# Two more weight tiles over w_hi and w_lo, places from head 7's end on, and MLP chains ahead of splits

## The chip, the cores and the metric

The program runs on the 8 cores of one Trainium2 chip. Each core computes its own tokens with all weights, and nothing is exchanged while it runs. The metric is the device time of the slowest core in microseconds.

## The reference

One layer of a streaming encoder on 512 prompt frames and 32 sample frames, width 2048, all in float32: RMS norm, one input projection (7 x 1024 columns and 16 gate columns), a differential attention group (8 heads) and an mLSTM group (8 heads), one output projection with residual add, RMS norm, and an MLP with squared ReLU (hidden 8192) with residual add. For the samples the attention also runs over a cache of 1024 keys and values. Cut to what matters for this change:

```python
x = x + jnp.concatenate([att, ml], axis=-1) @ p['w_out']
hn = rms_norm(x, p['norm2_w'])
x = x + jnp.square(jax.nn.relu(hn @ p['w_up'])) @ p['w_down']
```

## The kernel before

**Work.** Each core owns 64 prompt tokens and, on four cores, 8 sample tokens: 96 columns or rows (W) with padding. To reach float32 accuracy on TensorE (PE), every matmul is three passes: each operand is split into a high part (a copy by ScalarE, ACT, to the PE's format) and a low part (the difference, by VectorE, DVE), and hi x hi, hi x lo and lo x hi are summed.

**Stage A** is the input projection for eight heads in turn. Weight tiles [128, 2048] come in quarters to `raw_a` and are split to `w_hi` and `w_lo`, each four quarters wide (so each as large as one whole tile). The attention and mLSTM work of head h - 1 is woven between the quarters of head h. The last quarter's end is `quarter_done` at A_QUARTERS.

**Stage B** takes 152 tiles b of 1 MB. The first 24 (MIX) are four tiles of cached keys, four of cached values and 16 row tiles of the output projection; then come 128 tiles of the MLP. Key and value tiles go to PE as they are (`sample_scores` L862, `sample_values` L891), and `direct_done` counts them. Row and MLP tiles are split in two halves (`split_rows`: ACT L1306 for hi, DVE L1784 for lo) and multiplied at L908: `project(i)` for i = 0 to 15, then `up(f)` and `down(f)` over 16 blocks f, 4 tiles each, in the order up(0), up(1), down(0), up(2), down(1) and so on. In all, 144 tiles are split; tile numbers i count them, with i = 16 the first of the MLP.

**Places for raw tiles.** `slots()` gives each tile b its place: `raw_a` (4 places), M (1), X (6), Z, G, N (2) and R, all laid over buffers of stage A that are free by then. SP issues the loads strictly in the order of b (`load`, L518 to L546); each first waits until its place is free. The first 12 tiles wait for stage A's own buffers. A later tile waits for its tenant before: for the PE's product where that was a key or value tile, for both low halves (`b_lo_ready`) where it was split. The first use of G waits for `h_ready` of all heads (head 7's last normalisation, DVE L1653), N for `att_mixed` (DVE L1816), R for `rstd2_ready`.

**Places for split halves.** Six half buffers serve in turn (`b_half`): FIVE, FIRST, two halves over `w_hi` and `w_lo`, FOUR, SECOND. The ACT copy of half h waits until PE has used half h - 6 (`b_used`). The split therefore runs up to three tiles ahead of PE (`AHEAD`).

**Order on ACT and DVE** is written out by hand. In the MLP both run, for each tile i, first the split of tile i + 3, then what block f needs at that tile: after the last tile of `up(f)` the relu (`relu_norm`, DVE L1849) and the square (ACT L1356); after PE's transposes of the hidden rows (`to_features`, L1012) the split of these to `hid_hi` (ACT L1363) and `hid_lo` (DVE L1853), which `down(f)` needs.

**The second norm** lies between: when `project(15)` is done, DVE adds the residual rows `x_res` (L1832) to give `x2`, PE transposes them (L984), ACT copies and scales them to `mix_hi` (L1347), DVE makes `mix_lo` (L1836), and `up(0)` starts. Splits of tiles 16 and 17 come before this on both engines, that of tile 18 after it. `x_res` is loaded from GpSimd's (POOL's) queue (L638), which waits for `sT_done` (PE L880).

## Time and profile before

| | us |
|---|---|
| median of 3 runs | 978.89 |
| lowest and highest | 978.49, 1055.33 |
| the profiled execution | 980.11 |
| its span (slowest core, core 5) | 978.3 |
| spans of the eight cores | 972.3 to 978.3 |
| PE busy in the span | 950.5 (97%) |
| DVE, ACT busy | 700.3, 576.7 |
| mean granted clock of PE | 0.998 to 1.000 on every core |

The span runs from the first to the last instruction of the core; the 1.8 us between it and the execution's time lie around the program. All times of the trace count from the span's start, on core 5. Stage A ends at 507 us, `project` at 594 us; the rest is the MLP.

### The profile page before, as it was taken

How to read it: one execution, taken by the hardware profiler on the slowest of the kernel's cores; microseconds unless marked ns; L12 is line 12 of the kernel's file. 1: busy time of each engine (PE TensorE's matmuls, PEld its weight loads, DVE VectorE, ACT ScalarE, POOL GpSimd, SP SyncE). 2: the span in 40 equal slices, each digit the busy share in tenths (PEclk: the TensorE clock that was granted, in tenths of full speed). 3: DMA queues.
4: the chain of work that ended last, by engine and by line, in shares of the span. 5: the costliest groups of instructions: out<-in, count | busy, mean ns of one | idle time of the engine just before them, and what ended most of it. 6: DMA issues, size and time to landing. Idle time of an engine off the chain costs nothing.

```text
span 978.3 us, 12217 instructions; the slowest of 8 cores (972.3 to 978.3 us)
## 1 busy us (share of the span) xinstructions
PE 950.5 (97%) x4577; PEld 726.8 (74%) x4577; DVE 700.3 (72%) x1070; ACT 576.7 (59%) x875; POOL 21.6 (2%) x54
## 2 busy tenths in 40 slices
PE   6999999999999999999999999999999999999997
PEld 6987788777778888888888666677676676666664
DVE  6987764676585555555466468898888887878776
ACT  7756645445545343434354468777777776666664
POOL 1010200000000000000000000000000000000000
PEclk9999999999999999999999999999999999999999
DMA  9887752756555232615288999999999999999993
GB/s 273 250 236 216 182 153 75 163 143 159 152 164 147 86 89 83 159 40 147 82 269 267 306 313 339 343 340 327 344 345 332 340 337 341 338 339 339 341 342 136
DMA packets 58523, 229.22 MB, mean 234 GB/s; under 512 B 6992, under 2 KB 7632, under 8 KB 39040
## 3 DMA queue, kind: packets, MB, share of 16 engines
q1 hardware_dynamic: 56928, 224.55, 72.0%
q0 software_dynamic: 1248, 3.67, 3.0%
q8 instruction: 36, 0.59, 0.2%
q10 hardware_dynamic: 288, 0.22, 0.1%
q14 instruction: 23, 0.19, 0.1%
HBM read 227.05 MB, written 1.37 MB: 233 GB/s over the span
## 4 chain that ended last, share of the span: by engine, by line
PE 73%; DMA 18%; DVE 5%; ACT 3%; issue 1%; POOL 0%; SPq 0%; ACTq 0%
PE psum L671 31%; PE psum L908 20%; PE psum L689 6%; DMA raw_g<-in_mlp 4%; DMA raw_m<-in_mlp 4%; DMA raw_r<-in_mlp 4%; DMA raw_n<-in_mlp 3%; DMA raw_x<-in_mlp 3%; PE psum L674 3%; PE psum L653 3%; PE psum L891 1%; PE psum L862 1%; DVE b_five_lo L1784 1%; ACT b_five_hi L1306 1%; PE psum L780 1%
## 5 line engine op out<-in xcount | busy, mean ns | idle before, releaser
L671 PE MATMUL psum<-x_parts,w_hi 128*128 128x512 f32 x896 | 280.0, 394 | 0.2 <-DVE k_T L1538 0.2
L1047 ACT ACTIVATE w_hi<-raw_a 128x512 fp32r<-128x512 f32 (+1 forms) x228 | 140.4, 623 | 204.4 <-PE psum L671 166.8
L1398 DVE TENSOR_TENSOR w_lo<-raw_a,w_hi 128x512 fp32r<-128x512 f32 (+1 forms) x228 | 153.8, 684 | 139.1 <-ACT w_hi L1047 138.7
L671 PEld LDWEIGHTS psum<-x_parts,w_hi 128*128 128x128 f32 x896 | 165.8, 188 | 33.3 <-DVE k_T L1538 0.4
L671 PE MATMUL psum<-x_parts,w_lo 128*128 128x512 f32 x448 | 175.0, 391 | 0.0
L671 PEld LDWEIGHTS psum<-x_parts,w_lo 128*128 128x128 f32 x448 | 84.1, 188 | 18.2
L1784 DVE TENSOR_TENSOR w_lo<-raw_x,w_hi 128x1024 fp32r<-128x1024 f32 x56 | 66.6, 1221 | 16.5 <-ACT w_hi L1306 15.6
L908 PE MATMUL psum<-b_first,mix_hi 128*96 128x512 f32 x212 | 66.3, 394 | 0.0
L1306 ACT ACTIVATE w_hi<-raw_x 128x1024 fp32r<-128x1024 f32 x56 | 57.3, 1053 | 12.7 <-PE psum L908 6.5
L908 PE MATMUL psum<-b_first,hid_hi 128*96 128x512 f32 x172 | 53.9, 394 | 1.0 <-DVE b_first L1867 1.0
L1784 DVE TENSOR_TENSOR b_four<-raw_a,b_four 128x1024 fp32r<-128x1024 f32 x27 | 33.0, 1222 | 16.9 <-ACT b_four L1306 16.6
L908 PEld LDWEIGHTS psum<-b_first,mix_hi 128*96 128x96 f32 x212 | 34.0, 161 | 14.8
L908 PE MATMUL psum<-w_hi,mix_hi 128*96 128x512 f32 x108 | 43.3, 401 | 0.4 <-DVE mix_lo L1836 0.4
L908 PE MATMUL psum<-w_hi,mix_lo 128*96 128x512 f32 x108 | 42.5, 394 | 0.0
L908 PE MATMUL psum<-w_lo,mix_hi 128*96 128x512 f32 x108 | 42.5, 394 | 0.0
L908 PE MATMUL psum<-b_first,mix_lo 128*96 128x512 f32 x106 | 41.7, 393 | 0.0
L689 PE MATMUL psum<-w_hi,mine_hi 128*96 128x512 f32 x96 | 38.4, 400 | 1.8 <-DVE w_lo L1398 1.5
L1784 DVE TENSOR_TENSOR b_first<-raw_a,b_first 128x1024 fp32r<-128x1024 f32 x31 | 37.8, 1219 | 0.6
L1306 ACT ACTIVATE b_four<-raw_a 128x1024 fp32r<-128x1024 f32 x27 | 28.5, 1055 | 16.2 <-DMA raw_a<-in_mlp 8.7
L689 PE MATMUL psum<-w_hi,mine_lo 128*96 128x512 f32 x96 | 37.9, 395 | 0.0
L908 PEld LDWEIGHTS psum<-b_first,hid_hi 128*96 128x96 f32 x172 | 27.6, 161 | 13.7 <-DVE b_first L1867 1.9
L689 PE MATMUL psum<-w_lo,mine_hi 128*96 128x512 f32 x96 | 37.7, 392 | 0.0
(363 smaller groups left out, 1860.5 us busy)
## 6 DMA issues: line engine op xcount, KB each, us to landing
raw_a<-in_proj SPq DMA_DIRECT2D x224, 256.0 KB, 5.0
raw_x<-in_mlp SPq DMA_DIRECT2D x49, 1024.0 KB, 32.5
raw_a<-in_mlp SPq DMA_DIRECT2D x35, 1024.0 KB, 32.8
raw_n<-in_mlp SPq DMA_DIRECT2D x18, 1024.0 KB, 32.6
raw_x<-in_core SPq DMA_DIRECT2D x12, 1024.0 KB, 10.2
raw_m<-in_mlp SPq DMA_DIRECT2D x9, 1024.0 KB, 32.7
raw_a<-in_core SPq DMA_DIRECT2D x8, 1024.0 KB, 7.4
raw_g<-in_mlp SPq DMA_DIRECT2D x8, 1024.0 KB, 31.8
```

Of the source, the lines that this page charges most:

```text
L653: last = nc.tensor.matmul(out[:, half, :], w[:, s % 4, i * m:(i + 1) * m], x[:, k, half * HB:(half + 1) * HB], start=k == 0 and n_ == 0, s ...
L671: last = nc.tensor.matmul(one_bank(u), stationary, x[:, k, 0:SEQ], start=start, stop=stop)
L674: last = nc.tensor.matmul(out[:, half, :], stationary, x[:, k, half * HB:(half + 1) * HB], start=start, stop=stop)
L689: last = nc.tensor.matmul(psum[0:W, 4, :], x[:, k, :], w[:, s % 4, :], start=k == 0 and n_ == 0, stop=k == KT - 1 and n_ == 2)
L780: nc.tensor.matmul(psum[:, 5, 0:W], mv_tok[:, c, 0:DK], dec[:, c, :], start=c == 0, stop=False)
L862: last = nc.tensor.matmul(psum[:, 4, 0:SAMPLE_KEYS], q_all[:, h, :], tile[:, h * SAMPLE_KEYS:(h + 1) * SAMPLE_KEYS], start=h == 0, stop=h ...
L891: last = nc.tensor.matmul(out, sT[:, c, :], tile[:, c * 2 * DK:(c + 1) * 2 * DK], start=c == 0, stop=False)
L908: last = nc.tensor.matmul(out, x, b_half(part, half)[:, cols], start=start and n_ == 0, stop=stop and n_ == 2)
L1047: nc.scalar.activation(w_hi[:, s % 4, 0:n_], raw_quarter(s)[:, 0:n_], ACT.Copy).then_inc(hi_ready, 1)
L1306: nc.scalar.activation(b_half(0, half), raw(b)[:, half % 2 * HALF:(half % 2 + 1) * HALF], ACT.Copy).then_inc(b_hi_ready, 1)
L1398: nc.vector.tensor_tensor(w_lo[:, s % 4, 0:n_], raw_quarter(s)[:, 0:n_], w_hi[:, s % 4, 0:n_].bitcast(f32), ALU.subtract).then_inc(lo_read ...
L1784: nc.vector.tensor_tensor(b_half(1, half), raw(b)[:, half % 2 * HALF:(half % 2 + 1) * HALF], b_half(0, half).bitcast(f32), ALU.subtract).t ...
```

## The change

It has five parts.

1. The bytes of `w_hi` and `w_lo` first hold two raw tiles (`raw_w`, W_SLOT): tiles 12 and 13, the last two value tiles, as soon as stage A's last quarter is done. These places are used once.
2. Until half 16, four half buffers serve in turn; from half 16 on six again, with the two over `w_hi` and `w_lo` first taken when the last value tile has been multiplied. A half waits for PE's use of the half that had its buffer before (`half_in_place_of`).
3. Places over head 7's buffers: G, a new one T (used once) and R (moved) all wait for `h_ready` of all heads and hold tiles 19, 20 and 21. `x_res` moves into the bytes of the first N place; so that N place is first used by tile 43, after `rstd2_ready`, and the second by tile 31. POOL's load of `x_res` waits for `att_mixed` instead of `sT_done`.
4. In the MLP, `square`, `hidden_high`, `relu_norm` and `hidden_low` come ahead of the split of tile i + 3.
5. Smaller moves: ACT splits tile 8's second half behind `attended()`, and `attended_rows(1)` comes ahead of both halves; the attention half of the mix is split in two parts (2 heads, 6 heads), with PE's waits to match; the split of tile 17 stands on DVE behind the residual add; the last tile's quarters count on other semaphores.

```diff
+N_SLOT, R_SLOT, W_SLOT, T_SLOT = Z_SLOT + 1, Z_SLOT + 3, Z_SLOT + 4, Z_SLOT + 6
...
-B_HALVES = 6
-AHEAD = B_HALVES // 2
-LATER = {18: G_SLOT, 29: N_SLOT, 30: N_SLOT + 1, 41: R_SLOT}
+AHEAD = 3
+FIVE, FIRST, HIGH_W, LOW_W, FOUR, SECOND = range(6)
+SIX_FROM = 16
+
+def half_buffers():
+    order, ring = [], deque([FIVE, FIRST, FOUR, SECOND])
+    for half in range(2 * B_SPLIT):
+        if half == SIX_FROM:
+            ring.extendleft((LOW_W, HIGH_W))
+        order.append(ring.popleft())
+        ring.append(order[-1])
+    return order
+
+HALF_IN = half_buffers()
+
+def half_in_place_of(half):
+    return max((e for e in range(half) if HALF_IN[e] == HALF_IN[half]), default=None)
+
+LATER = {19: G_SLOT, 20: T_SLOT, 21: R_SLOT, 31: N_SLOT + 1, 43: N_SLOT}
...
-    order = [Z_SLOT, M_SLOT, 2, 3, 1, X_SLOT, X_SLOT + 1, 0] + [X_SLOT + i for i in range(2, RING_X)]
-    ring = deque([M_SLOT, 2, 3, X_SLOT + 1, 1, 0, X_SLOT] + [X_SLOT + i for i in range(2, RING_X)])
+    order = [Z_SLOT, M_SLOT, 2, 3, 1, X_SLOT, X_SLOT + 1, 0] + [X_SLOT + i for i in range(2, RING_X)] + [W_SLOT, W_SLOT + 1]
+    ring = deque([M_SLOT, 2, 3, X_SLOT + 1, 1, X_SLOT, 0] + [X_SLOT + i for i in range(2, RING_X)])
...
-        ring.append(slot)
+        if slot != T_SLOT:
+            ring.append(slot)
...
+                elif b < FIRST_OF_ALL and slot >= W_SLOT:
+                    sp.wait_ge(quarter_done, A_QUARTERS)
...
-                    if slot == G_SLOT:
+                    if slot in (G_SLOT, T_SLOT, R_SLOT):
                         sp.wait_ge(h_ready, HEADS)
-                    elif slot == R_SLOT:
+                    elif slot == N_SLOT:
                         sp.wait_ge(rstd2_ready, 1)
...
-            pool.wait_ge(sT_done, 1)
+            pool.wait_ge(att_mixed, 1)
             pool.dma_start(x_res[:], x_out).then_inc(res_loaded, 16)
...
-            split_rows(8)
             attended_rows(1)
+            split_rows(8, (0,))
             attended()
+            split_rows(8, (1,))
...
-            for i in range(9, KT + AHEAD - 1):
+            for i in range(9, KT + AHEAD - 2):
                 split_rows(i)
+            split_rows(KT + AHEAD - 2)
...
             for i in range(KT, B_SPLIT):
-                if i + AHEAD < B_SPLIT - 1:
-                    split_rows(i + AHEAD)
                 for f in range(BLOCKS):
                     if i == KT + up_tile(f) + 3:
                         square(f)
                     if i == HIGH_AT[f]:
                         hidden_high(f)
+                if i + AHEAD < B_SPLIT - 1:
+                    split_rows(i + AHEAD)
...
-            split_mix(3, slice(0, HEADS))
-            for i in range(9, KT + AHEAD - 1):
+            split_mix(3, slice(0, 2))
+            split_mix(4, slice(2, HEADS))
+            for i in range(9, KT + AHEAD - 2):
                 split_rows(i)
...
                 nc.vector.tensor_tensor(x2[:, s], out_bank(g), x_res[:, s], ALU.add).then_inc(x2_ready, 1)
+            split_rows(KT + AHEAD - 2)
             for k in range(KT):
```

On DVE the loop of the MLP is turned round in the same way, with `relu_norm` and `hidden_low`.

## Rows read from the trace of the kernel before

**Rows 1.** Page, part 2: GB/s in 40 slices of 24.5 us

```profile
GB/s 273 250 236 216 182 153 75 163 143 159 152 164 147 86 89 83 159 40 147 82 269 267 306 313 339 343 340 327 344 345 332 340 337 341 338 339 339 341 342 136
```

**Rows 2.** Windows: busy of PE, PEld, DVE, ACT, POOL, PEclk, DMA share, GB/s

```profile
505.00:590.00 85.00, 84.94 (x413) 60.73 (x413) 53.40 (x74) 47.35 (x67) 0.53 (x1) 1.00 0.93 300
...
800.00:900.00 100.00, 94.06 (x410) 64.09 (x409) 78.57 (x72) 66.51 (x72) 0.00 (x0) 1.00 1.00 339
```

**Rows 3.** Waits of SP's queue, 505 to 590: total, times, longest

```profile
SPq L546 <- DVE b_first L1784: 27.5, 9, 7.3
...
SPq L546 <- PE psum L891: 26.3, 4, 10.1
```

**Rows 4.** Windows inside the first stretch, same columns

```profile
520.00:525.00 5.00, 5.00 (x28) 4.11 (x27) 4.69 (x9) 0.92 (x2) 0.00 (x0) 1.00 0.62 192
...
540.00:550.00 10.00, 10.00 (x47) 5.92 (x47) 7.07 (x7) 4.65 (x7) 0.53 (x1) 1.00 1.00 282
```

**Rows 5.** Chain of waits: start, duration, what

```profile
954.75 0.67 DVE relu L1849
...
955.44 0.64 ACT hid L1356
...
705.89 22.17 PE psum L908 x96
```

**Rows 6.** Waits of PE, 830 to the end: total, times, longest

```profile
PE psum L908 <- DVE hid_lo L1853: 5.1, 5, 1.4
...
PE psum L1012 <- ACT hid L1356: 1.5, 1, 1.5
...
PE psum L908 <- DVE b_first L1867: 1.0, 2, 0.7
```

**Rows 7.** Window of the MLP: PE busy, PEclk, DMA share, GB/s

```profile
615.07:974.99 359.92, 347.95 (x1527) 1.00 0.96 327
```

**Rows 8.** Timeline, PE and DVE: start, duration, instruction

```profile
506.90 0.40 PE L671 MATMUL psum<-x_parts,w_lo 128*128 128x512 f32 x1
...
516.07 3.65 PE L862 MATMUL psum<-raw_a,q_all 128*128 128x256 f32 x16
...
530.43 0.26 DVE L1653 TENSOR_TENSOR ah<-psum,dabs 128x96 f32<-128x96 f32 x1
```

**Rows 9.** Lines by form, 640 to 960: split halves

```profile
L1306 ACT ACTIVATE w_hi<-raw_x 128x1024 fp32r<-128x1024 f32 x44 | 45.1, 1054 | 12.1 <-DMA raw_x<-in_mlp 6.2 <-PE psum L908 5.8
...
L1784 DVE TENSOR_TENSOR w_lo<-raw_x,w_hi 128x1024 fp32r<-128x1024 f32 x44 | 52.5, 1221 | 9.5 <-ACT w_hi L1306 8.6
```

**Rows 10.** Timeline, PE: project(4) and (6), second sides; DVE: att_mixed

```profile
552.14 0.47 PE L908 MATMUL psum<-w_hi,mix_hi 128*96 128x512 f32 x1
...
567.17 0.71 PE L908 MATMUL psum<-b_first,mix_hi 128*96 128x512 f32 x2
...
569.63 0.28 DVE L1816 SCALAR_TENSOR_TENSOR mix<-ah,an 128x64 f32<-128x64 f32 x1 [6.41 <-ACT ah L1055]
```

**Rows 11.** Timeline, DVE and PE around the second norm

```profile
593.79 2.47 DVE L1832 TENSOR_TENSOR x<-psum,x_res 96x512 f32<-96x512 f32 x4
...
596.18 3.76 DVE L1836 SCALAR_TENSOR_TENSOR mix_lo<-psum,sm,mix_hi 128x96 fp32r<-128x96 f32 x16
...
597.22 0.47 PE L908 MATMUL psum<-w_hi,mix_hi 128*96 128x512 f32 x1 [0.36 <-DVE mix_lo L1836]
...
614.74 0.55 PE L1012 MATMUL psum<-ident,hid 96*128 96x96 f32 x4 [0.66 <-ACT hid L1356]
```

**Rows 12.** x_res's load and landing; its queue from 546 to 548; DVE then

```profile
L638 POOL DMA_DIRECT2D x_res<-in_res x1: 531/531/531, 541.7 to 541.7; - x1
...
DMA to landing us min/median/max: 11.7/11.7/11.7
...
q0 software_dynamic: 23, 0.19, 29.8%
...
546.41 1.22 DVE L1784 TENSOR_TENSOR b_five_lo<-raw_a,b_five_hi 128x1024 fp32r<-128x1024 f32 x1
```

More of the change, by code:

```diff
@@ L281, in build @@
         raw_a = sb("raw_a", [P, RING_A, TILE])
+        with nc.sbuf_tensor("raw_w", [P, 2, TILE], f32) as raw_w:
+            pass
         w_hi, w_lo = sb("w_hi", [P, 4, QUARTER], f32r), sb("w_lo", [P, 4, QUARTER], f32r)
@@ L295, in build @@
             pass
-        with (nc.sbuf_tensor("x_res", [W, D_MODEL], f32) as x_res, nc.sbuf_tensor("x2", [W, D_MODEL], f32) as x2,
+        with nc.sbuf_tensor("above_r", [P, TILE], f32), nc.sbuf_tensor("raw_t", [P, TILE], f32) as raw_t:
+            pass
+        with (nc.sbuf_tensor("over_r", [P, TILE], f32), nc.sbuf_tensor("x2", [W, D_MODEL], f32) as x2,
               nc.sbuf_tensor("past_mix_lo", [P, PAST_MIX_LO], f32), nc.sbuf_tensor("relu", [W, BLOCK], f32) as relu, nc.sbuf_tensor("hid", [W, 2, BLOCK], f32) as hid,
@@ L336, in build @@
             pass
+        with nc.sbuf_tensor("x_res", [W, D_MODEL], f32) as x_res:
+            pass
         with nc.sbuf_tensor("att_rows", [HEADS * QS, HEADS * DK], f32) as att_rows:
@@ L375, in b_half @@
         def b_half(part, half):
-            i = half % B_HALVES
-            if i in (2, 3):
-                return (w_hi, w_lo)[part][:].rearrange("p a b -> p (a b)")[:, (i - 2) * HALF:(i - 1) * HALF]
-            if i in (1, 5):
-                return b_first[:, part, i // 5, :]
-            return b_four[:, part, :] if i == 4 else (b_five_hi, b_five_lo)[part][:]
+            i = HALF_IN[half]
+            if i in (HIGH_W, LOW_W):
+                return (w_hi, w_lo)[part][:].rearrange("p a b -> p (a b)")[:, (i - HIGH_W) * HALF:(i - HIGH_W + 1) * HALF]
+            if i in (FIRST, SECOND):
+                return b_first[:, part, i // SECOND, :]
+            return b_four[:, part, :] if i == FOUR else (b_five_hi, b_five_lo)[part][:]
         def up_tile(f):
@@ L434, in raw @@
                 return {M_SLOT: raw_m[:, 0, :], G_SLOT: raw_g[:], Z_SLOT: raw_z[:], R_SLOT: raw_r[:]}[s]
+            if s == T_SLOT:
+                return raw_t[:]
+            if s >= W_SLOT:
+                return raw_w[:, s - W_SLOT, :]
             if s >= N_SLOT:
@@ L494, in build @@
         proj_done, out_done, last_hi, last_lo = sem("proj_done"), sem("out_done"), sem("last_hi"), sem("last_lo")
-        last_loaded = [sem(f"last_loaded{i}") for i in range(4)]
         dve_self, act_self, pool_self = sem("dve_self"), sem("act_self"), sem("pool_self")
@@ L1296, in split_rows @@
                 for half in (2 * i + side for side in sides):
-                    if half == 1:
+                    if half_in_place_of(half) is not None:
+                        act.wait_ge(b_used, half_in_place_of(half) + 1)
+                    elif HALF_IN[half] in (FIRST, SECOND):
                         act.wait_ge(quarter_done, A_QUARTERS)
-                    elif half == 4:
-                        act.wait_ge(direct_done, 1)
-                    if half >= B_HALVES:
-                        act.wait_ge(b_used, half - B_HALVES + 1)
+                    elif HALF_IN[half] == FOUR:
+                        act.wait_ge(direct_done, DIRECT.index((KEYS, 0)) + 1)
+                    elif HALF_IN[half] in (HIGH_W, LOW_W):
+                        act.wait_ge(direct_done, DIRECT.index((VALUES, 3)) + 1)
                     nc.scalar.activation(b_half(0, half), raw(b)[:, half % 2 * HALF:(half % 2 + 1) * HALF],
@@ L1337, in _ @@
             act.wait_ge(att_mixed, 1)
-            nc.scalar.activation(mix_hi[:, 0:HEADS, :], mix[:, 0:HEADS, :], ACT.Copy).then_inc(mix_hi_ready, 1)
-            for i in range(9, KT + AHEAD - 1):
+            nc.scalar.activation(mix_hi[:, 0:2, :], mix[:, 0:2, :], ACT.Copy).then_inc(mix_hi_ready, 1)
+            nc.scalar.activation(mix_hi[:, 2:HEADS, :], mix[:, 2:HEADS, :], ACT.Copy).then_inc(mix_hi_ready, 1)
+            for i in range(9, KT + AHEAD - 2):
                 split_rows(i)
+            split_rows(KT + AHEAD - 2)
             for g in range(4):
@@ L1372, in _ @@
                         hidden_high(f)
+                if i + AHEAD < B_SPLIT - 1:
+                    split_rows(i + AHEAD)
             for g in range(4):
                 half = 2 * (B_SPLIT - 1) + g // 2
-                act.wait_ge(last_loaded[g], 16)
+                act.wait_ge(x_loaded[g], 32)
                 if g % 2 == 0:
-                    act.wait_ge(b_used, half - B_HALVES + 1)
+                    act.wait_ge(b_used, half_in_place_of(half) + 1)
                 nc.scalar.activation(b_half(0, half)[:, g % 2 * QUARTER:(g % 2 + 1) * QUARTER],
```

13 lines of the change are left out of this document (7 added, 6 removed).

## The prediction

> **What bounds the kernel now.** I read the page's part 2 first: from slice 25 on the rate stays near 340 GB/s, while slices 21 to 24 (489 to 587 us) stand at 269, 267, 306 and 313 [rows 1]. So the weight tiles of 1.05 MB stream at full rate only once the MLP has begun. The windows put this in numbers: 300 GB/s and a share of 0.93 from 505 to 590 us, 339 GB/s at a share of 1.00 later [rows 2]. A tile takes 1.049 MB / 339 GB/s = 3.09 us.
>
> Next, why the stream runs dry between 505 and 590 us: SP stands in front of loads for places whose tenant is still in use, 26.3 us in four waits for the value products (L891), 27.5 us in nine for splits [rows 3], the rest mainly for the key products (L862). In the worst 5 us the share is 0.62 [rows 4].
>
> Last, who pays. PE is busy 84.94 of 85 us in the dry stretch [rows 2]: the missing tiles are not missed there. Eight MLP tiles take PE 22.17 us, 2.77 each [rows 5], less than the 3.09 of their transfer, so PE eats up its stock until about 830 us; from 800 to 900 it is busy 94.06 us of 100 [rows 2]. After 830 it waits again and again, about 1 us each time: 5.1 us in five waits for hid_lo, 1.5 us for the last hid, 1.0 us for the last tile's quarters, the rest for splits [rows 6]; over the whole MLP it idles 359.92 - 347.95 = 12.0 us [rows 7]. Thus the end is set by the stream, and 11.0 us (12.0 without the last tile's 1.0) is what a stream that never ran late could give back.
>
> **The change, part by part.** The sum is made against the profiled execution: 980.11 us, of which 978.3 are its span and 1.8 lie around it. It is 1.2 us above the median of the runs, 978.89.
>
> *Two tiles over w_hi and w_lo.* Tiles 12 and 13 no longer wait for the first split and the second key product, but for the last projection matmul, which starts at 506.90 [rows 8]. Before, tile 13 could not go out until the L862 group that starts at 516.07 and takes 3.65 us had ended, at 519.7 [rows 8]. SP takes its loads in order, so this wait also held all that stood behind it; now it stands in front of tile 15, two tiles later.
>
> *Three places from head 7's end.* G, T and R open when the DVE instruction at 530.43 + 0.26 ends [rows 8], where only G did before. Tiles 19 to 21 go out there, and the first load that waits for a value product is tile 24 instead of 20. Of the four waits of 26.3 us two go, since the two places over w_hi and w_lo, where the last two value tiles now lie, get no second tenant; the other two come four tiles later, and 4 x 3.09 = 12.4 us of work in the queue is more than the longest of them (10.1).
>
> What this is worth: the stretch moved 300 x 85 = 25.5 MB, which at 339 GB/s takes 75.2 us, 9.8 us less than it took. That is the upper bound. The lower one is the time in which nothing moved, 0.07 x 85 = 5.9 us. Part of the deficit goes with x_res's load and only moves along with it: from 540 to 550 us the share is 1.00 and the rate 282, (339 - 282) / 339 x 10 = 1.7 us [rows 4]. I take 9.8 - 1.7 = 8.1 us for the stream. After 590 us it already ran at full rate, so nothing later is left to gain, and the lead of 8.1 us holds to the last tile if no wait of SP outlives the queue.
>
> A second stream limit is a page's. The Trainium skill, "HBM Reference", section "Access", puts the share of each of two cores that stream together at about 358 GB/s; the trace's 339 at a share of 1.00 is 5% under it [rows 2]. By 358 the stretch would take 71.2 us and the lead would be 13.8 - 1.7 = 12.1 us, and PE would set the end (the first rival); I keep to the 339.
>
> *MLP chains ahead of splits.* No instruction is added. Before, relu of the last block stands on DVE behind the split of a tile that has only just landed, runs at 954.75 for 0.67 us, then the square on ACT for 0.64 [rows 5], and PE waits 1.5 us for it [rows 6]. Now both go first, as soon as PE has finished the block's last up tile. I take these 1.5 us; bounds 0 (the next tile's landing sets PE anyway) and 2.5 (the last hid_lo wait, 5.1 / 5 = 1.0, goes too). The other waits for hid_lo are not added: there the stream is late, and PE would wait for the next tile instead.
>
> What the new order costs: split(i + 3) now stands behind 0.67 + 0.64 = 1.3 us of chain. It waited for PE's end of tile i before too, and PE has two tiles, 5.5 us, before it needs the first half, which takes 1.05 on ACT and 1.22 on DVE [rows 9]. 5.5 - 2.3 - 1.3 leaves 1.9 us. Cost 0; with no cover at all it would be 1.3 us a block for relu and as much again for hid, some 2.6 x 15 = 39 us.
>
> *Four halves until half 16.* A half now waits for the fourth last, not the sixth last. The tightest: half 13 waits for the second side of project(4), which starts at 552.14, takes half a tile (1.4 us) and ends near 553.6; with 1.05 + 1.22 it is ready at 555.9, and PE reads it at 567.17 [rows 10]. Cost 0 under 11 us of cover. If that went, PE would wait, and after its first 1 us (below) the end would wait with it.
>
> *Second norm.* Tile 17's split (two halves, 2.4 us on DVE) goes from before the residual add to after it. The add starts at 593.79 [rows 11] because that split ends only then; it can start about 1.5 us earlier. But the split now stands between it and xn_lo, which starts at 596.18 and which PE's first up matmul awaits at 597.22: 2.4 - 1.5, about 1 us later. The relu ahead of tile 22's split takes away PE's 0.66 us at 614.74 [rows 11]. Net +0.3 us on PE, hidden as PE is not what ends last; bounds -0.7 and +2.4.
>
> *att_mixed, mix split in two, x_res.* The split's second half on ACT and DVE comes ahead of the mixing, some 0.4 us, and the mix for two heads instead of eight returns about as much: 0. x_res is asked for at att_mixed, which comes from 569.63 + 0.28 = 569.9 [rows 10], instead of at 541.7; it was in place 11.7 us later [rows 12], so now at 582; it is needed near 592. Cost 0 with 10 us of cover. SP's queue is not held by it, as it goes out on POOL's.
>
> Sum: 978.3 - 8.1 - 1.5 = 968.7 us of span, 970.5 for a profiled execution, 969.3 on the scale of the median. PE's own floor is 978.3 - 11.0 + 0.3 = 967.6, so the stream still sets the end, by about 1 us.
>
> **The rivals.**
>
> *PE becomes the bound, and it is lower.* If the stream's lead is more than 9.8 us, the end is PE's. For it: 12.0 us counts only idle time after each matmul's modelled end; a wait also hides the overlap of a matmul with the next, 0.40 [rows 8] less 22.17 / 96 = 0.23 [rows 5], so 0.17 us in each of some eleven waits, 1.9 us more. 967.6 - 1.9 = 965.7 span, 966.3 on the median's scale. Against it: the upper bound of the lead is 9.8. Chance 0.12.
>
> *Given back.* Tiles 41 and 42 now find 14 places in turn where they found 15, so each waits for a split one tile later; with the lead, the queue holds 8 us less than it did when SP stands before the splits behind the second norm, which themselves come up to 1 us later. If it runs dry there for 3 to 4 us, or x_res comes late, the end is 972 to 977, taken as 974. There is a rule that speaks for the second: the Trainium skill, "SBUF — State Buffer", section "SBUF: two separate sides", has loads issued from GpSimd's queue wait for their descriptors while a DVE instruction holds the port pair that the two share. By that rule, if a split with its two SBUF inputs counted as one, x_res would wait until DVE's next pause at about 592 and land near 599. The trace speaks against it: from 546 to 548 us that queue moved 23 packets, and from 546.41 to 547.63 of it DVE was in one split [rows 12]. Without the rule a late x_res takes a queue wait of over 22 us where 11.7 was measured. Together 0.12.
>
> *Slower.* The chains put DVE and ACT behind PE. Place: every block's relu and hid, with split(i + 3) behind them. DVE has 2.44 us of halves for each tile of PE's 2.77 [rows 5, 9], so it gains on PE only 0.3 us a tile; if a wait at the chain costs it more than the 2 us or so that it gains between two chains, its lead of three tiles wears off and each chain's 1.3 us falls on PE. At half the price that is 39 / 2 = 19.5 us on the floor: 987. It decides from 1.9 us of extra latency on. Against it: DVE and ACT already wait for the same end of tile i today. Chance 0.05.
>
> *It doesn't do what it says:* the two tiles go out early but the queue then stands as long, 979. It would need the 26.3 us of waits to grow by what is won; nothing in the order of places says so. Chance 0.04.
>
> **How the numbers follow.** Forecast 0.67, own range 967 to 973 (lead 5.9 to 9.8, chain 0 to 2.5, not under PE's floor). The range of 964.5 to 977 takes in PE's bound and the given-back case, and leaves out the last two rivals and the edges. Faster by over 2% means under 959.3, about what a measurement of this kernel tells from no change; PE's floor forbids it unless PE works faster: 0.02. Slower by over 2%, over 998.5, is the slower rival at more than its half price: 0.03. Within 2%: 0.95.
>
> **What would show it.** Right: GB/s from 505 to 590 near 335; two of SP's four waits for L891 gone and no dry 5 us; PE's first wait for a split after 900 us and its idle time in the MLP near 3 us; no wait for the last hid. Wrong: PE idle before 830 us for b_lo halves (four halves, or chains), for x of the residual add (x_res), or a DMA share under 0.95 between 600 and 625 us (given back).

## The result and the profile after

The changed kernel takes 969.9 us (median), the kernel before 978.9: ratio 0.9905, 95% interval 0.9876 to 0.9934. Repeated beside two sets of experiments it gave 0.9911 (0.9897 to 0.9925) and 0.9905 (0.9891 to 0.992). So the change makes the kernel 0.9% faster, and no interval comes near 1. Slow executions, in which the cores of a die showed a lower clock (two of four of the kernel before, one of four of the changed one), are left out of all ratios. The profiled execution took 969.81 us with a span of 968.0 us on core 7; the other cores' spans are 963.6 to 966.9 us.

Lines have moved: SP's loads are L580 (L546 before), the matmuls against split weights L942 (L908), the value products L925 (L891), the key products L896 (L862), the splits L1341 on ACT and L1822 on DVE (L1306, L1784), xn_lo L1876 (L1836), the residual add L1871.

The page's part 2, GB/s in 40 slices of 24.2 us; it answers to [rows 1]:

```profile
GB/s 270 261 236 216 174 166 77 155 154 150 163 154 150 87 79 94 172 9 175 50 264 343 343 302 339 340 345 335 340 345 343 328 345 344 335 336 342 346 336 129
```

Slices 22 and 23 (508 to 557 us) now stand at 343 where 267 and 306 stood; slice 24 is the one that stays thin. Windows of core 7, columns as in [rows 2, 4]:

```profile
505.00:590.00 85.00, 85.00 (x414) 60.95 (x414) 54.51 (x75) 47.45 (x69) 0.53 (x1) 1.00 0.98 331
800.00:900.00 100.00, 100.00 (x443) 69.93 (x442) 86.34 (x81) 74.32 (x81) 0.00 (x0) 1.00 1.00 340
520.00:525.00 5.00, 5.00 (x28) 4.23 (x27) 4.09 (x6) 0.49 (x1) 0.00 (x0) 1.00 1.01 338
565.00:570.00 5.00, 5.00 (x29) 3.49 (x28) 2.66 (x4) 3.39 (x9) 0.00 (x0) 1.00 0.73 262
```

300 GB/s became 331 and the share 0.93 became 0.98. The worst 5 us of before (0.62) are full; one stretch, 565 to 570, is thin. From 800 to 900 us PE no longer waits at all. Waits of SP's queue from 505 to 590 us (total, times, longest), to lay beside [rows 3]:

```profile
SPq L580 <- DVE b_first L1822: 30.9, 10, 6.8
SPq L580 <- PE psum L925: 15.9, 2, 11.1
SPq L580 <- PE psum L896: 10.3, 3, 8.3
SPq L580 <- DVE w_lo L1822: 10.3, 3, 6.4
```

Two of the four waits for value products are gone, but SP stands in front of places about as long as before. What changed is how much work lies in the queue when it does: that is why waits of SP are read beside the DMA share. Waits of PE from 505 us to the end, which answer to [rows 6, 11]:

```profile
PE psum L942 <- DVE mix_lo L1876: 2.6, 1, 2.6
PE psum L942 <- DVE b_five_lo L1822: 1.3, 1, 1.3
PE psum L942 <- DVE w_lo L1907: 1.0, 2, 0.7
```

No wait for hid_lo or the last hid is left, and the first wait for the stream comes at 946 us on this core: the second line, 1.3 us for a tile's split (the third is the wait for the quarters of the last tile). New is the first line, 2.6 us ahead of the first up matmul, on every core.

**Where the 10 us came from.** The spans' mean over the cores fell from 975.9 to 965.8 us, 10.1 us. The last landing of a weight tile came at 954.95 instead of 963.73 us (means over the cores, from the trace's DMA records), 8.8 us of it; the time from that landing to the end fell from 12.2 to 10.9, 1.3 us. The table follows the stream through all the runs below. Where a landing or a load is meant, a tile's number is its place b among the 152 loads; where a split is meant, it is i. The columns are from the issue-to-landing records of the trace, each landing less the start of the last projection matmul on that core (506 to 510 us), mean of the eight cores; "tail" is PE's last matmul start less the last landing.

```
kernel                     tile 24  tile 31  tile 48  last   tail   ratio to before [95%]
before                      60.1     83.8    136.4    457.0   8.6
changed kernel              49.9     76.0    128.9    448.5   7.2   0.9905 [0.9876, 0.9934]
after_again                 49.9     76.2    129.0    449.1   7.9   0.9911 [0.9897, 0.9925]
after_third                 49.9     76.0    128.9    447.1   8.1   0.9905 [0.9891, 0.9920]
splits_first                50.1     76.2    128.9    448.6   8.8   0.9923 [0.9910, 0.9936]
split_woven                 49.8     76.1    129.3    449.0   7.3   0.9913 [0.9899, 0.9927]
split_before_adds           49.4     76.1    129.1    448.9   7.4   0.9909 [0.9893, 0.9925]
w_tiles_late                57.7     82.2    135.2    456.0   7.9   0.9974 [0.9961, 0.9986]
w_tiles_as_before           54.8     79.7    132.6    454.0   8.1   0.9950 [0.9937, 0.9962]
one_place_open              52.1     82.2    135.4    456.0   7.7   0.9957 [0.9944, 0.9969]
half_the_bytes              48.7     70.7    121.5    413.4  41.2   0.9866 [0.9852, 0.9879]
x_res_quarter               50.2     74.6    129.2    448.7   7.4   0.9890 [0.9877, 0.9904]
x_res_quarter_short_norm    50.6     74.8    129.0    449.8   7.5   0.9902 [0.9888, 0.9915]
short_norm_split19_early    49.8     74.6    128.2    446.5   7.8   0.9888 [0.9870, 0.9906]
both_combined               49.4     75.3    129.3    447.6   7.8   0.9908 [0.9891, 0.9926]
tile30_half_early           49.8     75.4    128.9    447.4   8.0   0.9900 [0.9885, 0.9915]
chains_on_before            59.5     83.9    136.5    457.0   7.3   0.9985 [0.9976, 0.9994]
x_res_late_on_before        58.5     86.3    139.1    459.3   8.9   1.0023 [1.0014, 1.0032]
```

The three runs of the changed kernel agree within 0.2 us up to tile 48 and spread by 2 us at the last landing; a difference of 1 us is therefore read at tile 48, not at the end. Landings are of one profiled execution each. The changed kernel did not run beside w_tiles_late, w_tiles_as_before, one_place_open, half_the_bytes, x_res_quarter and x_res_quarter_short_norm; their ratios, each to the kernel before beside it, are compared with ratios from other sets of runs.

### The profile page after: what moved, and what is told of

The parts are those of the page before. It is cut to its first block, busy times and chain, and to the rows that moved or that the text cites. A ratio compares the mean times of both kernels' runs of the same rounds, so it can differ in the third digit from the quotient of the medians.

```text
span 968.0 us, 12222 instructions; the slowest of 8 cores (963.6 to 968.0 us)
## 1 busy us (share of the span) xinstructions
PE 948.6 (98%) x4577; PEld 729.0 (75%) x4577; DVE 697.3 (72%) x1071; ACT 573.6 (59%) x876; POOL 21.6 (2%) x54
## 4 chain that ended last, share of the span: by engine, by line
PE 90%; DMA 4%; DVE 4%; ACT 1%; issue 0%; POOL 0%; SPq 0%; ACTq 0%; DVEq 0%
PE psum L942 36%; PE psum L705 31%; PE psum L723 6%; DMA raw_x<-in_mlp 4%; PE psum L708 3%; PE psum L687 3%; PE psum L925 1%; PE psum L896 1%; DVE w_lo L1822 1%; PE psum L814 1%; PE psum L812 1%; PE psum L796 1%; PE psum L794 1%; DVE w_lo L1436 1%; PE psum L803 1%; ACT w_hi L1083 1%
## 5 line engine op out<-in xcount | busy, mean ns | idle before, releaser
L942 PE MATMUL psum<-b_first,mix_hi 128*96 128x512 f32 x224 | 71.2, 399 | 0.0
L1822 DVE TENSOR_TENSOR b_first<-raw_x,b_first 128x1024 fp32r<-128x1024 f32 x47 | 57.3, 1220 | 0.1
L942 PE MATMUL psum<-b_first,hid_hi 128*96 128x512 f32 x168 | 52.4, 393 | 0.0
L1341 ACT ACTIVATE b_first<-raw_x 128x1024 fp32r<-128x1024 f32 x47 | 49.5, 1053 | 2.6 <-PE psum L942 2.6
L942 PEld LDWEIGHTS psum<-b_first,mix_hi 128*96 128x96 f32 x224 | 36.4, 163 | 16.2 <-issue 0.4
L942 PE MATMUL psum<-b_first,mix_lo 128*96 128x512 f32 x112 | 44.6, 398 | 0.0
L1822 DVE TENSOR_TENSOR w_lo<-raw_n,w_hi 128x1024 fp32r<-128x1024 f32 x32 | 37.7, 1220 | 4.1 <-ACT w_hi L1341 4.1
L1822 DVE TENSOR_TENSOR b_five_lo<-raw_x,b_five_hi 128x1024 fp32r<-128x1024 f32 x28 | 34.2, 1221 | 6.9 <-ACT b_five_hi L1341 6.9
L942 PE MATMUL psum<-b_four,mix_hi 128*96 128x512 f32 x112 | 36.5, 408 | 2.6 <-DVE mix_lo L1876 2.6
L942 PE MATMUL psum<-w_hi,mix_hi 128*96 128x512 f32 x96 | 38.3, 399 | 0.0
L1822 DVE TENSOR_TENSOR b_first<-raw_a,b_first 128x1024 fp32r<-128x1024 f32 x31 | 37.8, 1220 | 0.2
L942 PE MATMUL psum<-w_lo,mix_hi 128*96 128x512 f32 x96 | 37.8, 394 | 0.0
L942 PE MATMUL psum<-w_hi,mix_lo 128*96 128x512 f32 x96 | 37.8, 393 | 0.0
```

Of the source, the lines that this page charges most:

```text
L942: last = nc.tensor.matmul(out, x, b_half(part, half)[:, cols], start=start and n_ == 0, stop=stop and n_ == 2)
L1341: nc.scalar.activation(b_half(0, half), raw(b)[:, half % 2 * HALF:(half % 2 + 1) * HALF], ACT.Copy).then_inc(b_hi_ready, 1)
L1822: nc.vector.tensor_tensor(b_half(1, half), raw(b)[:, half % 2 * HALF:(half % 2 + 1) * HALF], b_half(0, half).bitcast(f32), ALU.subtract).t ...
```

## The experiments

**The changed kernel again**, as a yardstick.

> The changed kernel once more, as the yardstick of the three runs beside it. Theory (the stream of weight tiles sets the end, PE is 1 to 2 us under it): ratio to the kernel before 0.9905 within 0.002, so about 969.5 us; last tile landing some 8.8 us earlier than before; PE idle 2.6 us ahead of the first up matmul on every core. Rival (PE already sets the end, its idle time ahead of the first up matmul and the lower granted clock behind it fall on the end): the same time here, but in this run too the cores with a granted clock under 1.0 between 595 and 605 us are the last to end.

Measured: 971.85 us beside 980.85 on that chip. The granted clock fell behind the 2.6 us wait on five cores of eight this time. Windows of core 0, columns as above:

```profile
590.00:600.00 10.00, 7.38 (x43) 5.40 (x42) 8.64 (x14) 7.08 (x20) 0.00 (x0) 1.00 0.99 333
600.00:605.00 5.00, 5.00 (x16) 3.38 (x15) 4.60 (x13) 4.94 (x7) 0.00 (x0) 0.66 0.99 338
```

From 600 to 605 us PE is shown as busy all the time, yet the window counts 16 matmuls; at full clock it counts 23 to 24. Yet cores 0 to 3, which lost most, have spans of 966.4 to 968.7 us, and core 7, at full clock there, ends last with 970.9. In this run the rival's second half fell; in the third run of the changed kernel, below, it holds for the two slowest cores.

**Chains behind the splits again**, on ACT as shown and on DVE alike.

```diff
             for i in range(KT, B_SPLIT):
+                if i + AHEAD < B_SPLIT - 1:
+                    split_rows(i + AHEAD)
                 for f in range(BLOCKS):
...
-                if i + AHEAD < B_SPLIT - 1:
-                    split_rows(i + AHEAD)
```

> Splits go ahead of the MLP chains again, all else as changed. Theory: the chain was worth 1.4 us at the end (mean over the cores of the time from the last landing to the end, 12.2 before, 10.9 after), so the waits for the last hid (about 1.5 us) and hid_lo come back and the time is 0.5 to 1.5 us above the repeated run of the changed kernel, 970.5 on its scale. Rival (the order matters all through the MLP, not only in the last block): 3 us or more above it, with PE waits for hid_lo before 830 us. Second rival (the chain gave nothing, the end was the last tile's anyway): within 0.3 us.

Measured: 972.92 us, 1.1 us above the yardstick, with intervals that overlap; tail 8.8 us instead of 7.9. Waits of PE from 830 us on, core 4:

```profile
PE psum L942 <- DVE hid_lo L1893: 2.0, 2, 1.3
PE psum L1048 <- ACT hid L1394: 1.1, 1, 1.1
```

The wait for the last hid is back, on four of the eight cores, and between the first up matmul and 830 us no core waits. **The chains alone on the kernel before** (the reverse edit there):

> The kernel before, with nothing but the MLP chains put ahead of the splits. Theory: the stream stays as late as before (last landing 457.0 us after the last projection matmul, mean of the cores, within 0.6), and only the end behind it shortens: PE's last matmul follows the last landing by 7.3 to 7.7 us instead of 8.6, no waits for the last hid or hid_lo; time 0.9 to 1.3 us less, ratio 0.9985 to 0.999. Rival (the chains cost PE elsewhere, with new waits for b halves before 830 us): ratio 1.000 or more. Rival (in the changed kernel they matter only because the stream is early): ratio 1.000.

Measured: the last landing stayed at 457.0, the tail fell from 8.6 to 7.3, ratio 0.9985 with an interval just under 1. So the chains are worth 1.3 us on the kernel before, behind the last landing; on the changed kernel they are worth about 1 us by the medians and the tail, which the intervals do not tell from 0.

**Who pays for the 2.6 us wait.** On DVE the split of tile 17 stands between the residual add and xn_lo. Timeline of DVE, changed kernel, core 7 (start, duration, instruction):

```profile
591.37 2.71 DVE L1871 TENSOR_TENSOR x<-psum,x_res 96x512 f32<-96x512 f32 x4 [1.24 <-PE psum L942]
593.99 2.34 DVE L1822 TENSOR_TENSOR w_lo<-raw_x,w_hi 128x1024 fp32r<-128x1024 f32 x2
596.26 3.68 DVE L1876 SCALAR_TENSOR_TENSOR mix_lo<-psum,sm,mix_hi 128x96 fp32r<-128x96 f32 x16
```

The add begins 2.4 us earlier than in [rows 11], but xn_lo does not. Two edits shorten the wait:

```diff
             for k in range(KT):
+                if k in (4, 8):
+                    split_rows(KT + AHEAD - 2, (k // 4 - 1,))
```

> On DVE the two halves of tile 17 stand after xn_lo 0 to 3 and after xn_lo 4 to 7, instead of ahead of all sixteen. PE's wait ahead of the first up matmul should fall from 2.6 to about 0.9 us, 1.7 us less, and the granted clock stay at 1.0 between 595 and 605 us if the long idle stretch is what lowered it. Theory (the stream sets the end): 0 to 1 us less than the repeated run of the changed kernel, about 969; PE's waits for b halves after 900 us grow by 1 to 1.7 us instead. Rival (PE sets the end): 1.7 us less on cores with full clock and up to 4 us on those that lost it, 966 to 968.

and, with the split ahead of the adds as before:

```diff
+            split_rows(KT + AHEAD - 2)
             dve.wait_ge(res_loaded, 16)
...
-            split_rows(KT + AHEAD - 2)
             for k in range(KT):
```

> Tile 17's split stands on DVE ahead of the residual adds again, as in the kernel before; all else as changed. Theory: the first up matmul starts 0.7 to 1.0 us earlier than in the changed kernel, with PE's idle time now in short pieces among the transposes, the granted clock stays at 1.0, and the time is within 0.7 us of the repeated run, as the stream sets the end. Rival (PE sets the end): 0.7 to 1.0 us less, up to 3.5 us less where the clock had fallen. If the clock still falls on cores 4 and 7, the single wait of 2.6 us was not what lowered it.

Measured: 971.83 and 971.81 us beside the yardstick's 971.85. In split_woven the wait fell to 1.2 us and no core lost clock. Windows of its core 0:

```profile
590.00:600.00 10.00, 8.85 (x49) 6.41 (x48) 7.92 (x16) 7.27 (x21) 0.00 (x0) 1.00 0.98 330
600.00:605.00 5.00, 4.60 (x20) 2.98 (x19) 5.00 (x12) 4.94 (x8) 0.00 (x0) 1.00 1.01 346
```

Waits of PE on that core from 590 us on:

```profile
PE psum L942 <- DVE b_five_lo L1822: 1.9, 3, 1.3
PE psum L942 <- DVE mix_lo L1877: 1.2, 1, 1.2
PE psum L942 <- DVE w_lo L1908: 1.0, 2, 0.7
```

What PE wins at 597 us it waits for tiles later: waits for b_five_lo come to 1.9 us there, 0.4 of it before 900 us, and on the yardstick's core 0 there were none. In split_before_adds PE waits 0.2 and 0.4 us around the transposes. After 900 us every core of both runs waits for splits ahead of the last tile's, by 0.6 us or more, and the last landing is where it was: in these runs the stream sets the end.

**PE's own end.** Each MLP tile but the last loads only its first half, which serves twice; the other half of those weights stays out of the MLP.

```diff
-                sp.dma_start(raw(b), src).then_inc(raw_loaded[SLOT_OF[b]], 16)
+                cols = slice(0, HALF if b >= MLP_AT else TILE)
+                sp.dma_start(raw(b)[:, cols], src[:, cols]).then_inc(raw_loaded[SLOT_OF[b]], 16)
```

> The MLP tiles but the last load only their first half, which serves for both halves of the product (the MLP is left uncomputed for the other half of its weights). PE, ACT and DVE do the same work, the stream has half the bytes to bring. It shows PE's own end. Theory (the stream sets the end of the changed kernel by 1 to 3 us): no PE wait for b halves after 830 us, time 1 to 3 us less than the changed kernel, 967 to 969, ratio 0.988 to 0.9895. Rival (PE sets the end already): ratio 0.991, no difference. The prediction's figures for PE's own end are 965.7 to 967.6 of span.

Measured: 968.34 us, ratio 0.9866, spans 962.8 to 966.6. The ratio is lower than the theory's 0.988 to 0.9895. From 640 us on PE waits for nothing but the last tile (core 3):

```profile
PE psum L947 <- DVE w_lo L1912: 0.9, 2, 0.7
```

PE's last matmul starts 454.6 us after the last projection matmul (mean), where the three runs of the changed kernel have 455.8, 457.0 and 455.2. So without the stream PE ends 0.6 to 2.4 us earlier in the mean, and by the ratio, that of the slowest core, about 4 us. The wait for the last tile stays although the last landing comes 41 us earlier; it is not the stream's. PE's own end, 966.6 us of span, lies between the prediction's 965.7 and 967.6, but by luck: in it is a fall of the clock behind the 2.6 us wait that neither figure had. The three cores that kept full clock end at 962.8 to 963.9, the other five at 965.8 to 966.6.

**The two parts of the stream's gain.** First the two early tiles, released by what released their forerunners; in the first run both by the later event:

```diff
-                    sp.wait_ge(quarter_done, A_QUARTERS)
+                    sp.wait_ge(direct_done, DIRECT.index((KEYS, 1)) + 1)
```

> The two tiles over w_hi and w_lo wait for the second key product, as tile 13 did before (519.7 us), not for the last projection matmul (507); the places and everything else as changed. Theory (bytes that are not moved while the queue is empty are lost for good, apart from what a later empty stretch takes up): the queue runs empty after tile 11's landing at 515.7, some 4.5 us are lost; the thin stretch at 565 to 570 us (share about 0.7) takes up some 1.5 of it; the last landing is 3 us later than in the changed kernel, lead 5.5 instead of 8.5, time 972.5 where the changed kernel has 969.9 (ratio to before 0.9935). Rival (the three places by themselves keep the queue full until 590, the early tiles are not needed): ratio 0.991. Rival (the early tiles are nearly all of it): lead under 2 us, ratio 0.998 or more.

Measured: 0.9974, lead at the last landing 1.0 us. The theory's 5.5 missed: both tiles went out at 519, where before the first had gone at 511, so this edit costs more than the part it was to undo. Two windows of its core 0:

```profile
515.00:520.00 5.00, 5.00 (x28) 4.25 (x27) 3.72 (x5) 4.54 (x8) 0.00 (x0) 1.00 0.26 108
520.00:525.00 5.00, 5.00 (x28) 4.08 (x27) 4.86 (x10) 1.08 (x2) 0.00 (x0) 1.00 0.60 195
```

With each released by its own event of before:

```diff
-                elif b < FIRST_OF_ALL and slot >= W_SLOT:
-                    sp.wait_ge(quarter_done, A_QUARTERS)
+                elif b < FIRST_OF_ALL and slot == W_SLOT:
+                    sp.wait_ge(b_lo_ready, 2)
+                elif b < FIRST_OF_ALL and slot > W_SLOT:
+                    sp.wait_ge(direct_done, DIRECT.index((KEYS, 1)) + 1)
```

> The changed kernel with its two tiles over w_hi and w_lo released exactly as tiles 12 and 13 were before: by the first split (511.1 us) and by the second key product (519.7). In w_tiles_late both waited for the latter, which is later than before, and 1.0 us of the lead was left. Theory (the time in which the queue is empty is lost until a place is waited for that is late anyway): tile 15 lands some 3 us earlier than there, about 26.5 us after the last projection matmul as before, and the lead is 3.5 to 4.5 us at tiles 48 and the last, ratio 0.9945 to 0.9955. Rival (the places are worth nothing without the early tiles): lead 1, ratio 0.9975.

Measured: 0.995, lead 3.8 us at tile 48 and about 3 at the last landing. So the early tiles carry about half. Next the places: G alone at head 7's end.

```diff
-LATER = {19: G_SLOT, 20: T_SLOT, 21: R_SLOT, 31: N_SLOT + 1, 43: N_SLOT}
+LATER = {19: G_SLOT, 31: N_SLOT + 1, 41: R_SLOT, 43: N_SLOT}
```

> Of the places that open at head 7's end only G is used then, as before; T is never used and R from tile 41 on. The tiles over w_hi and w_lo go early as changed. Theory: the first load behind a value product is then tile 22 instead of 24, SP stands there from 534 to 545.6 us with two tiles less in the queue, and the split that releases at 569.7 is waited for by tile 28 instead of 30: some 6 us of the lead are lost, 2.5 are left, ratio 0.9965 (975.5 us). Rival (the two parts add up evenly): lead 4, ratio 0.995. Rival (the early tiles alone are enough, the places only shift the wait): ratio 0.991.

Measured: 0.9957, lead 1.0 us where 2.5 was expected; the ratio shows more gain than the expected 0.9965, which this lead does not explain. The stream falls behind at 565 us, by more than expected (core 3):

```profile
565.00:570.00 5.00, 5.00 (x29) 3.52 (x28) 2.64 (x3) 3.39 (x8) 0.00 (x0) 1.00 0.59 192
570.00:575.00 5.00, 5.00 (x24) 3.50 (x23) 4.26 (x5) 5.00 (x7) 0.53 (x1) 1.00 0.74 228
```

At tile 48 the places alone keep a lead of 3.8 us and the early tiles alone 1.0; together they give 7.5. At the landings they do not add up: a tile that goes out early is worth something only if the next wait finds the queue still filled. The times do not show this surplus: the ratios are worth 4.9, 4.2 and about 9 us, with the chains' 1.3 us in each, and their intervals are over 1 us wide on either side.

**x_res.** The prediction took 1.7 us off for it, as a loss that is the same wherever it lies. On the kernel before, asked for at att_mixed:

```diff
-            pool.wait_ge(sT_done, 1)
+            pool.wait_ge(att_mixed, 1)
             pool.dma_start(x_res[:], x_out).then_inc(res_loaded, 16)
```

> The kernel before, with x_res asked for only once att_mixed stands (570 us) instead of at 541.7. The prediction took 1.7 us of DMA time for it, wherever it lies. Theory as the prediction had it: the bytes only move along, all landings from 48 on within 0.5 us of before, ratio 1.000. Second theory (between 541 and 553 us they lay in an empty stretch and cost nothing, behind 570 they stand in a full queue): landings from 48 on 1 to 2.3 us later, ratio 1.001 to 1.002. A third outcome, 1.7 us earlier, would mean that they pushed weight tiles back at 541.

Measured: 1.0023 and landings 2.7 us later at tile 48; the second theory, by a little more than its range. And in the changed kernel, with a quarter of it loaded and added four times (the other columns of the residual are left out):

> x_res loads only its first 512 columns, which are added to all four parts (the residual is left out for the rest): 0.59 MB less for the stream between 570 and 582 us, 1.7 us at 339 GB/s. Theory (the stream is full but for 565 to 572, and x_res's bytes push all later tiles back): every landing from 48 on 1.3 to 1.7 us earlier, and the end 0.5 to 1.5 us earlier as PE's own end is near, ratio 0.9895 to 0.9905. Rival (x_res falls into the empty stretch and costs nothing): landings and time as in the changed kernel, 0.991.

Measured: tile 31 lands 1.4 us earlier, tile 48 at 129.2, no earlier than ever. The ratio, 0.989, lies a little under the theory's range, with an interval that overlaps those of the changed kernel, so it decides nothing. The landings, which the theory had 1.3 to 1.7 us earlier from tile 48 on, decide for the rival, though not for its reason: the bytes do count at tile 31, and the gain is lost between tiles 39 (99.7 instead of 100.7) and 44 (116.3 in both). The stream runs thinner there: from 106 to 108 and from 108 to 110 us after the last projection matmul it moves 291 and 282 GB/s (mean of the cores, from the DMA records), in the changed kernel 328 and 343.

**What takes it back.** Tile 40 waits for the place that the split of tile 18 frees, behind the second norm. In addition to x_res_quarter, only every fourth xn_lo is computed:

```diff
-            for k in range(KT):
+            for k in range(3, KT, 4):
                 dve.wait_ge(xn_hi_ready, 4 * (k // 4) + 4)
...
```

> x_res_quarter, and DVE computes only every fourth xn_lo (the low part of the normed input is left out for the others), so that the splits behind the second norm are done some 1.6 us earlier. In x_res_quarter tile 39 landed 1.2 us earlier than in the changed kernel, but tile 40, whose place the first of these splits releases at 602 us, landed as late as ever. Theory (that release caps the lead): tile 40 goes out at about 600.5 us after shift of the run, landings from 48 on 1 to 1.7 us earlier than the changed kernel's 129.0 us after the last projection matmul, time 1 to 1.7 us less, ratio 0.989 or below, down to PE's own end of 0.9866. Rival (something else caps the stream at these landings): 129.0 again and ratio 0.9895 to 0.991.

Measured: tile 40 went out 1.35 us earlier, tile 41 did not, and tile 48 landed at 129.0. The release of tile 40 alone is not the cap. Tile 41 waits for tile 19's split, which on ACT stands behind the second norm's square. With that split ahead as well:

```diff
             split_rows(KT + AHEAD - 1)
+            split_rows(KT + AHEAD)
             link(nc.scalar.activation(x_res[:], x2[:], ACT.Square, accum_out=ssq[:]))
...
-                if i + AHEAD < B_SPLIT - 1:
+                if KT < i and i + AHEAD < B_SPLIT - 1:
                     split_rows(i + AHEAD)
```

> x_res_quarter_short_norm (a quarter of x_res loaded, every fourth xn_lo computed), and on ACT the split of tile 19 ahead of the square and root of the second norm. There tile 40 went out 1.35 us earlier than in the changed kernel, but tile 41 as late as ever (99.0 us after the last projection matmul), as its place waits for this split. Theory (the releases of tiles 40 and 41 take back what x_res's missing bytes gave): tile 41 goes out 2 us earlier, tile 48 lands at 127.6 to 128.3, ratio 0.9885 to 0.9895. Rival (not these releases but the stream itself, 3.1 us a tile): tile 48 at 129.0, ratio 0.990.

Measured: tile 41 went out 1.8 us earlier and tile 48 landed at 128.2, 0.6 to 0.8 us earlier than in any run of the changed kernel; ratio 0.9888 beside the yardstick's 0.9905, intervals overlapping. The landings bear the theory out, with about half of the 1.45 us. Tile 42, which waits for tile 20's split, still went out at 101.4 us (101.3 in the changed kernel); whether it holds the other half was not tried.

**The real kernel's thin stretch.** Tile 30 goes out at 569.4 us, as the split of tile 8 frees its place. ACT, changed kernel, core 7:

```profile
560.26 1.06 ACT L1341 ACTIVATE b_first<-raw_a 128x1024 fp32r<-128x1024 f32 x1 [0.26 <-PE psum L942]
564.42 0.59 ACT L1318 ACTIVATE att_rows<-psum 64x512 f32<-64x512 f32 x1 [3.11 <-PE psum L927]
564.92 1.05 ACT L1341 ACTIVATE w_hi<-raw_a 128x1024 fp32r<-128x1024 f32 x1
566.63 0.23 ACT L1325 ACTIVATE ah<-psum 128x64 f32<-128x64 f32 x1 [0.66 <-PE psum L935]
566.89 0.26 ACT L1326 ACTIVATE ah<-ah 128x64 f32<-128x64 f32 x1
567.05 1.05 ACT L1341 ACTIVATE w_hi<-raw_a 128x1024 fp32r<-128x1024 f32 x1
```

Its halves go to w_hi, which holds a value tile until 564.4; the second even stands behind the copy and the square of the attended rows. Yardstick for two edits:

> The changed kernel as the yardstick of the three runs beside it: ratio to before 0.9905 to 0.9915; tile 30 out 63.2 us after the last projection matmul and landed at 69.4 to 69.9, tile 48 landed at 129.0.

Measured: 969.11 us, as expected. But the end of this run differs from those of the other two: six of its eight cores wait for no split ahead of the last tile's, and two for 1.2 to 1.8 us. The slowest, core 1 (967.1 us), is one of the six, and its granted clock fell most (0.58 from 600 to 605 us). There PE, with its wait and its clock loss, set the end and not the stream; in the first run that holds for one core of eight, in after_again for two. So the stream and PE's own end lie so close together that the 2 us spread of the last landing decides which of them ends a core. Then the two halves in one piece:

```diff
-            split_rows(8, (0,))
+            split_rows(8)
             attended()
-            split_rows(8, (1,))
```

> The changed kernel with tile 8's second half split right behind its first, ahead of the mixing. Tile 30 goes out at 62.2 instead of 63.2 us after the last projection matmul; att_mixed comes some 0.35 us later, with 0.6 us of cover at PE's project(8). Theory (tile 30's release limits the lead): tile 31 lands 0.9 us earlier and tile 48 0.5 to 0.9. Rival (given back between tiles 39 and 44): tile 31 0.9 us earlier, tile 48 at 129.0, ratio as the changed kernel.

Measured: 969.1 us, tile 31 lands 0.6 us earlier, tile 48 at 128.9. And three moves in one, this edit, that of split_woven and tile 19's split ahead of the square:

> The changed kernel with three moves and nothing left out: tile 8's second half split right behind its first (ACT, ahead of the mixing), tile 17's halves woven into xn_lo as in split_woven, tile 19's split ahead of the second norm's square on ACT. Theory (tile 30's release limits the lead): tile 30 goes out 0.9 us earlier, tile 48 lands 0.5 to 0.9 us earlier, no fall of the granted clock at 595 to 605 us, time 0.5 to 1 us less than the changed kernel. Rival (given back between tiles 39 and 44 as in x_res_quarter): landings and time as in the changed kernel within 0.3 us.

Measured: no fall of the clock on any core, tile 31 0.8 us earlier, tile 48 at 129.3, ratio 0.9908. In both the rival holds: what is won at tile 30 is given back by tile 44. No edit that leaves nothing out beats the changed kernel measurably.

## Where the prediction held, and where it failed

The predicted time, 969.3 us, stands 0.6 us from the measured 969.9, and in the profiled run the stream sets the end on seven of eight cores, as forecast; in after_third it does so on two. Its steps one by one:

**The chances were the step that failed.** The prediction put 0.95 on "within 2%" and called 2% "about what a measurement of this kernel tells from no change". The runs can tell a much smaller difference from no change: the intervals here are 0.0009 to 0.003 wide on either side, and chains_on_before stands clear of 1 at 0.15%. A forecast of 969.3 with an own range of 967 to 973 lies wholly below 978.9; its likeliest answer should have been "faster, by 1%". The error was a bound that was taken over instead of being read from the runs: the median shown and the lowest run beside it, 978.89 and 978.49, are 0.04% apart.

**Stream, 8.1 us forecast, 8.8 measured** (landings; 7.9 to 9.9 against the last projection matmul in three runs). The size held, in part by luck; two of its sub-steps did not. "x_res only moves along", with the same 1.7 us wherever it lies, was wrong: before, x_res lay ahead of a wait at which the stream ran empty anyway, and moving it into the full stretch costs the kernel before 2.3 to 2.7 us (x_res_late_on_before). In the changed kernel the lead of 10.3 us at tile 24 is 7.8 at tile 31, and three quarters of x_res account for 1.4 of that (x_res_quarter). Nor is it x_res that holds the lead at 7.5 us at tile 48, near the forecast 8.1: with a quarter of it loaded, the lead there is no larger. For "nothing later is left to gain, the lead holds" missed that the releases behind the second norm (tiles 40 to 44) cap it. The rival "given back" had named this place; it does not act as a loss but as a ceiling, met when anything more is gained. The Trainium skill, "HBM Reference", section "Specifications (TRN2)" (the prediction names the section "Access"), gives about 358 GB/s for each core of a pair when both stream; the trace stays at 340 with a share of 1.00, and the lead of 12.1 us that the prediction worked out from 358 did not come. The Trainium skill, "SBUF — State Buffer", section "SBUF: two separate sides", has loads from GpSimd's queue wait while DVE holds the shared ports; here x_res, issued at 570.5, moved its bytes from 574 to 582 and landed 12.0 us later (11.7 in [rows 12]) although DVE ran splits without a pause from 575 to 585, so the trace shows no such wait behind splits.

**Four halves, forecast at nothing "under 11 us of cover".** The cover counted was PE's. But a split also frees a place, and SP was not asked. Nor was half 13 the tightest: halves 16 and 17, tile 8's, are the first over w_hi and w_lo and wait for the last value tile; tile 30 waits for them, and the share falls to 0.73 from 565 to 570. At the end it cost nothing that could be measured, but because of the ceiling at tiles 40 to 44 (tile30_half_early), not because of the cover.

**Chains, 1.5 us forecast:** 1.3 measured in the tail on the kernel before, about 1 on the changed one. Right in kind, as was the 0 for the splits behind them: in the profiled run PE waits for nothing from 600 to 900 us on any core.

**Second norm, "net +0.3 us on PE".** The first up matmul starts 0.5 us later (597.5 instead of 597.0, mean), as forecast at about 1. But the add and the transposes now come early, so PE idles 2.6 us in one piece, and on two to five cores the clock falls after it: not foreseen. The forecast "hidden, as PE is not what ends last" carried it where the stream was late: split_woven took half of the wait and the clock loss away, and the time stayed at 971.8. In after_third, where the stream came earliest, it was not hidden on six cores, the slowest among them.

**att_mixed, mix split, x_res's landing:** 0, with x_res landed at 582.5 and added from 591.4 on.

## What to carry to other kernels

When buffers serve fewer tenants, ask not only whether the reader of the buffer waits but also what its writer frees: here the split frees a place, and a later split starves the stream where PE feels nothing. Parts that fill a queue do not add up; each counts only until the next release that comes late, so undo them one by one and look at several landings along the stream. Before choosing what counts as no change, look at the spread of the runs. Where two limits lie within that spread, ask core by core which of them ended it.

## What the runs showed of the hardware

After PE's idle stretch of 2.6 us ahead of the first up matmul its clock fell on two, five and five cores of eight in three profiled runs of the same kernel, with granted clocks of 0.58 to 0.87 from 600 to 605 us, a mixture of the 1.2 and 2.4 GHz levels; from 605 to 620 all were at 1.00. With the wait cut to 1.2 us it fell on none of eight in two runs (split_woven, both_combined). With short pauses around the transposes it fell there on one of eight (0.92 in split_before_adds; 0.93 in the kernel before). What it cost is seen in half_the_bytes, where PE sets the end: from the last projection matmul to PE's last matmul the three cores at full clock take 453.5 us, the five whose clock fell 455.0 to 456.2, so 1.5 to 2.7 us more. The windows of core 7 of the changed kernel count 17 matmuls in 5 us where 24 stand at full clock:

```profile
600.00:605.00 5.00, 5.00 (x17) 3.42 (x16) 4.38 (x4) 4.29 (x7) 0.00 (x0) 0.68 1.01 338
605.00:610.00 5.00, 5.00 (x24) 3.44 (x23) 4.19 (x5) 3.72 (x4) 0.00 (x0) 1.00 1.01 357
```
